# The adaLN modulation sums move from VectorE to ScalarE products and GpSimd adds

## The chip, the cores and the metric

The kernel runs on one core of a Trainium2 chip. In the profile PE is TensorE, DVE is VectorE, ACT is ScalarE, POOL is GpSimd and SP is SyncE, whose queue issues every DMA here. The metric is device time in microseconds (us), the median over runs. All arithmetic is fp32.

## The reference

Two transformer blocks over 256 tokens of width 2048. The first mixes dilated attention and a gated recurrence (HGRN2) and is modulated by a condition vector `c`; the second has stick-breaking attention and its own MLP. The part that matters here is the modulation of the first block:

```python
mod = (jax.nn.silu(c) @ w_ada[l] + b_ada[l])          # [1, 2048] @ [2048, 6 * 2048]
shift1, scale1, gate1, shift2, scale2, gate2 = split(mod, 6)
h = rms_norm(x, norm1_w) * (1 + scale1) + shift1
proj = h @ w_in                                        # 7 * 1024 columns
...                                                    # attention and recurrence
x = x + gate1 * (mix @ w_out)
h2 = rms_norm(x, norm2_w) * (1 + scale2) + shift2
x = x + gate2 * (square(relu(h2 @ w_ff1)) @ w_ff2)
```

It is a product of one row with a matrix of 100 MB. shift1 and scale1 are needed before the first projection; the other four sections, 16 blocks of 512 columns or 64 MB (binary), only after `w_out`.

## The kernel before

Each big matrix product is cut into chunks: 512 rows of a weight by 512 columns, 1 MB, one of the four places of the tile `raw`. For each chunk SP loads `raw` (L355), ACT copies it to `w_hi`, a rounded form (L202, `split_hi`), DVE forms the rest `w_lo = raw - w_hi` (L206, `split_lo`) and PE runs 24 matmuls of 512 columns (L216 to L218). There are four places, so chunk n+4 is split after chunk n has been multiplied.

The projection has 56 chunks. A slot is the step of one chunk: in slot s PE multiplies chunk s, while ACT and DVE split chunk s+4. Slots 0 to 15 and 16 to 31 are two groups of the recurrence, slots 32 to 43 and 44 to 55 two groups of attention. The work that follows a group (the stage) is spread over the slots of the next group: on DVE the recurrence stage updates `bT` and `kT` level by level (L952 to L955) and copies masked scores to `AM` (L973 to L983), the attention stage does a softmax (L1066 to L1079). A tail of slots 56 to 63 holds the last attention stage and the first chunks of `w_out`.

The last four modulation sections are added up in the shadow of this, by pieces of 512 KB. Each slot takes one quarter, that is two pieces. SP loads them into `ada_ring`, four places that lie in the tile X (L366); DVE multiplies a piece [128 x 1024] by the value of silu(c) on each partition and adds it to `ada_acc`, in one scalar_tensor_tensor (L895, and L892 for the first of a block), and counts `ring_used`, for which SP waits before it loads into that place again. After 16 pieces two blocks of 512 columns are done, and `ada_collect` (a transpose L879 and a reduction L881, twice) leaves partial sums in `ada_part` for PE. The slots 7, 15, ..., 63 collect two blocks each. Since SP works in order, the weight load that stands behind a ring load waits with it.

At the end SP waits for all 128 pieces and then loads `x` back into X (L407), and behind that the chunks of `w_out` from the ninth on.

POOL has little to do in this part: `power` (L491) raises [128 x 8] mean squares to -1/2. It waits for DVE (`sum_rdy`), and DVE waits for it (`rstd_rdy`). There is one such job at step 11 of each recurrence stage and one at slots 36, 40, 48 and 52, and one after the tail, in front of the normalisation and the turn of MIX (L264, L253).

```python
for q in (2 * quarter, 2 * quarter + 1):
    k, acc = q % KT, ada_acc[:, q // KT % 2, :, :].rearrange("p c n -> p (c n)")
    dve.wait_ge(ring_in[q % CH], 16 * (q // CH + 1))
    ...
```

## Time and profile before

| | us |
|---|---|
| median of 3 runs (2595.39 to 2598.98) | 2596.66 |
| the profiled execution | 2595.39 |
| its span in the trace | 2593.6 |
| DVE busy over the span | 1674.8 (65%) |
| ACT busy | 991.0 (38%) |
| PE matmul busy | 2361.1 (91%) |
| POOL busy | 62.1 (2%) |

The span is what the trace covers; the execution is 1.8 us longer. The stretch of the 64 slots lies between 137 us and 630 us: the first DVE split of slot 0 starts at 136.8 us, the `power` job behind the tail at 630.1 us.

### The profile page before, as it was taken

The page shows a single profiled execution, that of the slowest core. Times are in us where ns is not written, and L with a number is a line of the kernel's source. Part 1 is how long each engine was busy: PE and PEld are TensorE (multiplying, and loading weights), DVE is VectorE, ACT ScalarE, POOL GpSimd, SP SyncE. Part 2 cuts the span into 40 slices and gives each one's busy share as a digit, 9 for nine tenths or more (in the row PEclk, how much of TensorE's full clock was granted, in tenths as well). Part 3 has the DMA queues.
Part 4 walks back from the last instruction along what each step waited for, and adds up shares of the span by engine and source line. Part 5 has one row for each costly group of instructions (what it writes and reads, how often), then busy time and mean ns, then how long its engine had stood idle before and what let it go on. Part 6 is the DMA issues. An engine that isn't in the chain of part 4 may idle for free.

```text
span 2593.6 us, 27785 instructions
## 1 busy us (share of the span) xinstructions
PE 2361.1 (91%) x10794; PEld 1959.0 (76%) x10794; DVE 1674.8 (65%) x1420; ACT 991.0 (38%) x745; POOL 62.1 (2%) x63
## 2 busy tenths in 40 slices
PE   0498988776899999999999899998999999999999
PEld 0487776565688888888888688887788888888887
DVE  7899898877655555556555855565665555555564
ACT  1143222333343333333343355565343434333432
POOL 0000000000000000000000200000000000000000
PEclk9999998887999999999999999999999999999999
DMA  7898785766545555555555454453455555555553
GB/s 316 330 360 321 248 290 199 251 215 210 165 153 188 194 184 189 193 186 186 194 190 167 139 185 163 146 168 122 152 190 194 192 182 192 188 186 192 191 182 112
DMA packets 232897, 519.13 MB, mean 200 GB/s; under 512 B 9657, under 2 KB 10114, under 8 KB 228226
## 3 DMA queue, kind: packets, MB, share of 16 engines
q1 hardware_dynamic: 232834, 518.27, 59.0%
q8 instruction: 42, 0.69, 0.1%
q14 instruction: 21, 0.17, 0.0%
HBM read 516.14 MB, written 2.10 MB: 200 GB/s over the span
## 4 chain that ended last, share of the span: by engine, by line
PE 74%; DVE 13%; issue 6%; ACT 2%; DMA 2%; DVEq 1%; POOL 1%; POOLq 0%; ACTq 0%; SPq 0%
PE PS L216 23%; PE PS L218 23%; PE PS L217 23%; DVE ada_acc L895 4%; ACT w_hi L202 2%; DVE MS L854 1%; PE PS L1337 1%; DMA ada_raw<-in_w_ada_dram 1%; DVE w_lo L206 1%; DVE GN L292 1%; DMA raw<-in_w_in_dram 1%; POOL rstd L491 1%; PE PS L1370 1%; DVE rt L879 0%; DVE ada_part L881 0%
## 5 line engine op out<-in xcount | busy, mean ns | idle before, releaser
L206 DVE TENSOR_TENSOR w_lo<-raw,w_hi 128x2048 fp32r<-128x2048 f32 x392 | 899.0, 2295 | 788.3 <-ACT w_hi L202 785.6
L202 ACT ACTIVATE w_hi<-raw 128x2048 fp32r<-128x2048 f32 x392 | 749.9, 1915 | 1202.4 <-PE PS L218 1140.6
L216 PE MATMUL PS<-w_hi,A_hi 128*128 128x512 f32 x2112 | 840.1, 398 | 24.4 <-DVE A_lo L300 16.8
L217 PE MATMUL PS<-w_lo,A_hi 128*128 128x512 f32 x2112 | 828.8, 392 | 0.0
L218 PE MATMUL PS<-w_hi,A_lo 128*128 128x512 f32 x2112 | 828.6, 392 | 0.0
L216 PEld LDWEIGHTS PS<-w_hi,A_hi 128*128 128x128 f32 x2112 | 402.2, 190 | 109.1 <-DVE A_lo L300 17.2
L218 PEld LDWEIGHTS PS<-w_hi,A_lo 128*128 128x128 f32 x2112 | 400.5, 190 | 85.0
L217 PEld LDWEIGHTS PS<-w_lo,A_hi 128*128 128x128 f32 x2112 | 401.4, 190 | 81.3 <-issue 0.5
L216 PE MATMUL PS<-w_hi,H_hi 128*128 128x512 f32 x1024 | 402.9, 393 | 0.1
L218 PE MATMUL PS<-w_hi,H_lo 128*128 128x512 f32 x1024 | 399.4, 390 | 0.0
L217 PE MATMUL PS<-w_lo,H_hi 128*128 128x512 f32 x1024 | 398.9, 390 | 0.0
L216 PEld LDWEIGHTS PS<-w_hi,H_hi 128*128 128x128 f32 x1024 | 192.7, 188 | 40.3 <-issue 1.4
L218 PEld LDWEIGHTS PS<-w_hi,H_lo 128*128 128x128 f32 x1024 | 192.5, 188 | 40.4
L217 PEld LDWEIGHTS PS<-w_lo,H_hi 128*128 128x128 f32 x1024 | 192.7, 188 | 39.4 <-issue 0.5
L895 DVE SCALAR_TENSOR_TENSOR ada_acc<-X,sc,ada_acc 128x1024 f32<-128x1024 f32 x120 | 153.8, 1282 | 7.1 <-DVE ada_acc L895 0.3
L1320 PE MATMUL PS<-ones,MS 128*128 128x1 f32 x64 | 13.9, 352 | 89.9 <-DVE MS L854 89.9
L1320 PEld LDWEIGHTS PS<-ones,MS 128*128 128x128 f32 x64 | 13.8, 332 | 90.2 <-issue 58.1
L854 DVE SCALAR_TENSOR_TENSOR MS<-ada_raw,sc,MS 128x2048 f32<-128x2048 f32 x30 | 70.5, 2352 | 3.7 <-DMA ada_raw<-in_w_ada_dram 1.8
L1197 DVE TENSOR_TENSOR ACC<-ACC,PS 128x1024 f32<-128x1024 f32 x60 | 72.9, 1215 | 0.0
L1197 DVE TENSOR_TENSOR X<-X,PS 128x1024 f32<-128x1024 f32 x60 | 72.9, 1214 | 0.0
L491 POOL TENSOR_TENSOR rstd<-ssq,mhalf 128x8 f32<-128x8 f32 x19 | 35.1, 1846 | 1106.2 <-DVE ssq L317 1106.2
L277 ACT ACTIVATE A_hi<-GN 128x512 fp32r<-128x512 f32 x24 | 15.1, 630 | 117.9 <-DVE GN L292 117.9
(248 smaller groups left out, 1143.8 us busy)
## 6 DMA issues: line engine op xcount, KB each, us to landing
raw<-in_w_ff_dram SPq DMA_DIRECT2D x128, 1024.0 KB, 5.1
X<-in_w_ada_dram SPq DMA_DIRECT2D x128, 512.0 KB, 5.6
raw<-in_mlp_w_in_dram SPq DMA_DIRECT2D x64, 1024.0 KB, 5.4
raw<-in_mlp_w_out_dram SPq DMA_DIRECT2D x64, 1024.0 KB, 4.9
...
```

The costliest lines, as they stand in the source:

```text
L202: act.activation(w_hi[:, j, :, :], raw[:, j, :, :], ACT.Copy).then_inc(hi_rdy, 1)
L206: dve.tensor_tensor(w_lo[:, j, :, :], raw[:, j, :, :], w_hi[:, j, :, :].bitcast(F32), ALU.subtract).then_inc(lo_rdy, 1)
L216: pe.matmul(bank(pair + t), h, w_hi[:, j, k, :], start=first, stop=False)
L217: pe.matmul(bank(pair + t), h, w_lo[:, j, k, :], start=False, stop=False)
L218: mm = pe.matmul(bank(pair + t), l, w_hi[:, j, k, :], start=False, stop=last)
L292: ins = dve.tensor_scalar(tmp[:, pos % 2, S * k:S * k + S], bank(banks[pos % len(banks)], S * k, S * k + S), g[:, kt:kt + 1], s[:, kt:kt + ...
L491: pool.tensor_tensor(rstd[:, :], ssq[:, :], mhalf[:, :], ALU.pow).then_inc(rstd_rdy, 1)
L854: ins = dve.scalar_tensor_tensor(out=MS[:, h, :], in0=sl, scalar=sc[:, k:k + 1], in1=MS[:, h, :], op0=ALU.mult, op1=ALU.add)
L895: ins = dve.scalar_tensor_tensor(out=acc, in0=ada_ring[:, q % CH, :], scalar=sc[:, k:k + 1], in1=acc, op0=ALU.mult, op1=ALU.add)
L1197: dve.tensor_tensor(ac, ac, PS[:, b:b + 2, :], ALU.add).then_inc(acc_read, 1)
L1320: mm = pe.matmul(bank(6, KT * h + k, KT * h + k + 1), MS[:, h, k * P:k * P + P], ones[:, 0:1], start=True, stop=True)
L1337: mm = pe.transpose(bank(first_bank + i, P * q, P * q + P), src[:, t, HD * h:HD * (h + 1)], ident[:, :])
```

## The change

The two pieces of a quarter are laid out otherwise: a piece is now two row blocks of one 512 column block, [128 x 2 x 512], so that 8 pieces make a block and each partition is written in two runs of 2 KB in place of one of 4 KB. ACT multiplies each half by its silu(c) value in place, in the ring (`ada_products`, two activations of [128 x 512] a piece). POOL adds the pieces up (`ada_sums`): one add of [128 x 1024] for each piece but the first of a block, and one of [128 x 512] at a block's end that joins the halves, with a drain behind each add. The ring places are given back to SP by POOL, the first two of a block together. DVE keeps the transpose and the reduction, once a block and three slots later. POOL's `power` jobs stand between its adds, in its one queue. Two unused tiles (`to_line_a`, 384 bytes a partition, and `to_line_b`, 352 bytes) are dropped, so the tiles behind them lie at other addresses; X stands ahead of both.

```diff
 def ada_collected(slot):
-    return [slot // 4 - 1, slot // 4] if slot % 8 == 7 else []
+    return [q // 4 for q in ada_quarters(slot - 3) if q % 4 == 3] if slot >= 3 else []
...
         X = sb("X", [P, T, D])
-        to_line_a = sb("to_line_a", [P, 96])
...
-        to_line_b = sb("to_line_b", [P, 88])
...
+            ada_b = a["w_ada"].rearrange("a (k p) (b n) -> p (a k) b n", p=P, n=NC_)
...
                     if q >= CH:
                         sp.wait_ge(ring_used, q - CH + 1)
-                    sp.dma_start(ada_ring[:, q % CH, :], ada_b[:, q % KT, D // NC_ + q // KT, :]).then_inc(ring_in[q % CH], 16)
+                    sp.dma_start(ada_ring[:, q % CH, :, :],
+                                 ada_b[:, 2 * (q % 8):2 * (q % 8) + 2, 2 * D // NC_ + n, :]).then_inc(ring_in[q % CH], 16)
...
+            def ada_sums(quarter):                       # POOL
+                n, j = quarter // 4, quarter % 4
+                acc = ada_acc[:, n % 2, :, :]
+                for q in (2 * quarter, 2 * quarter + 1):
+                    w = ada_ring[:, q % CH, :, :]
+                    pool.wait_ge(prod_rdy, q + 1)
+                    if q % 8 == 0:
+                        continue
+                    if q % 8 == 1:
+                        if n >= 2:
+                            pool.wait_ge(acc_turned, n - 1)
+                        pool.tensor_tensor(acc, ada_ring[:, (q - 1) % CH, :, :], w, ALU.add).then_inc(ring_used, 2)
+                    else:
+                        pool.tensor_tensor(acc, acc, w, ALU.add).then_inc(ring_used, 1)
+                    pool.drain()
+                if j == CH - 1:
+                    pool.tensor_tensor(acc[:, 0, :], acc[:, 0, :], acc[:, 1, :], ALU.add).then_inc(acc_rdy, 1)
...
+                    for quarter in ada_quarters(CH * B0 + s):    # POOL, behind the power of the slot
+                        ada_sums(quarter)
+            for slot in range(CH * OUT0, ADA_SLOTS - 1):
+                for quarter in ada_quarters(slot):
+                    ada_sums(quarter)
             power(done)
+            for quarter in ada_quarters(ADA_SLOTS - 1):
+                ada_sums(quarter)
             power(done + 1)
...
+            def ada_products(quarter):                   # ACT
+                for q in (2 * quarter, 2 * quarter + 1):
+                    act.wait_ge(ring_in[q % CH], 16 * (q // CH + 1))
+                    for c in range(2):
+                        k, w = 2 * (q % 8) + c, ada_ring[:, q % CH, c, :]
+                        ins = act.activation(w, w, ACT.Copy, scale=sc[:, k:k + 1])
+                    ins.then_inc(prod_rdy, 1)
...
                     split_hi(act, B0 + s // CH + 1, s % CH)
+                    for quarter in ada_quarters(CH * B0 + s):
+                        ada_products(quarter)
...
-                dve.transpose(rtf, ada_acc[:, n // 2 % 2, n % 2, :])
+                dve.wait_ge(acc_rdy, n + 1)
+                dve.transpose(rtf, ada_acc[:, n % 2, 0, :]).then_inc(acc_turned, 1)
...
-                        ins = dve.scalar_tensor_tensor(out=acc, in0=ada_ring[:, q % CH, :], scalar=sc[:, k:k + 1],
-                                                       in1=acc, op0=ALU.mult, op1=ALU.add)
-                    ins.then_inc(ring_used, 1)
...
                 split_lo(dve, OUT0 + 3, j)
+                if j == 1:
+                    ada_collect(ADA_BLOCKS - 1)
```

On DVE, in the first slots of the second recurrence group (slots 14 to 16), this stood in a row before:

```order
L206 TENSOR_TENSOR w_lo<-raw,w_hi 128x2048
L895 SCALAR_TENSOR_TENSOR ada_acc<-X,sc,ada_acc 128x1024 x2
L206 TENSOR_TENSOR w_lo<-raw,w_hi 128x2048
L895 SCALAR_TENSOR_TENSOR ada_acc<-X,sc,ada_acc 128x1024 x2
L879 STREAM_TRANSPOSE rt<-ada_acc 128x512
L881 TENSOR_REDUCE ada_part<-rt 128x16
L879 STREAM_TRANSPOSE rt<-ada_acc 128x512
L881 TENSOR_REDUCE ada_part<-rt 128x16
L206 TENSOR_TENSOR w_lo<-raw,w_hi 128x2048
L892 TENSOR_SCALAR ada_acc<-X,sc 128x1024
L895 SCALAR_TENSOR_TENSOR ada_acc<-X,sc,ada_acc 128x1024
```

And this stands there now, up to slot 18 (L204 is the split, L920 and L922 the collection, L974 to L977 the update of `bT` and `kT`):

```order
L204 TENSOR_TENSOR w_lo<-raw,w_hi 128x2048
L920 STREAM_TRANSPOSE rt<-ada_acc 128x512
L922 TENSOR_REDUCE ada_part<-rt 128x16
L204 TENSOR_TENSOR w_lo<-raw,w_hi 128x2048 x2
L982 TENSOR_TENSOR GN<-PS,GN 128x1024
L995 TENSOR_TENSOR AM<-PS,ident 128x1024
L204 TENSOR_TENSOR w_lo<-raw,w_hi 128x2048
L974 TENSOR_TENSOR bT<-bT,E 128x512
L975 TENSOR_TENSOR kT<-kT,E 128x512
L977 TENSOR_TENSOR MIX<-E 128x512
L1005 COPY_PREDICATED AM<-lv_mask,PS 128x1024
```

Two of the instructions of a slot are gone from DVE; the splits and the updates follow each other directly.

On POOL there was one row for all nine `power` jobs (L491, x9). At the end of the tail its queue now reads (L505 and L507 the adds of [128 x 1024], L510 the joining add):

```order
L505 TENSOR_TENSOR ada_acc<-X 128x1024 [waits prod_rdy,acc_turned]
L507 TENSOR_TENSOR ada_acc<-ada_acc,X 128x1024 [waits prod_rdy] x4
L491 TENSOR_TENSOR rstd<-ssq,mhalf 128x8 [waits sum_rdy]
L507 TENSOR_TENSOR ada_acc<-ada_acc,X 128x1024 [waits prod_rdy] x2
L510 TENSOR_TENSOR ada_acc<-ada_acc 128x512
L491 TENSOR_TENSOR rstd<-ssq,mhalf 128x8 [waits sum_rdy]
```

The two adds of the last quarter stand behind the `power` job that closes the tail, and with them the last two counts of `ring_used`.

On ACT the first two slots now read as follows; before, only the L200 rows (L202 there) stood in them:

```order
L560 ACTIVATE X<-X,sc 128x512 [waits ring_in0]
L560 ACTIVATE X<-X,sc 128x512
L560 ACTIVATE X<-X,sc 128x512 [waits ring_in1]
L560 ACTIVATE X<-X,sc 128x512
L200 ACTIVATE w_hi<-raw 128x2048 [waits chunk_done,raw_in1]
L560 ACTIVATE X<-X,sc 128x512 [waits ring_in2]
```

The split of the next chunk stands behind the products of this slot's quarter, and these wait for the ring.

## Rows read from the trace of the kernel before

**Rows 1.** The page's chain that ended last, shares of the span by line

```profile
PE PS L216 23%; PE PS L218 23%; PE PS L217 23%; DVE ada_acc L895 4%; ACT w_hi L202 2%; DVE MS L854 1%; PE PS L1337 1%; DMA ada_raw<-in_w_ada_dram 1%; DVE w_lo L206 1%; DVE GN L292 1%; DMA raw<-in_w_in_dram 1%; POOL rstd L491 1%; PE PS L1370 1%; DVE rt L879 0%; DVE ada_part L881 0%
```

**Rows 2.** Windows: length; busy PE, PEld, DVE, ACT, POOL; PEclk, DMA share, GB/s

```profile
137.00:227.00 90.00, 90.00 (x421) 75.18 (x420) 84.34 (x63) 35.59 (x23) 0.00 (x0) 1.00 0.97 362
227.00:317.00 90.00, 74.83 (x382) 62.95 (x381) 78.17 (x72) 22.96 (x15) 0.21 (x1) 0.94 0.77 256
317.00:387.00 70.00, 62.43 (x311) 52.90 (x310) 63.67 (x56) 21.90 (x13) 1.43 (x1) 0.95 0.84 288
387.00:430.00 43.00, 30.53 (x147) 25.70 (x146) 36.61 (x48) 8.55 (x5) 3.61 (x1) 0.86 0.62 209
430.00:498.00 68.00, 55.44 (x258) 46.14 (x258) 54.95 (x68) 22.56 (x21) 5.25 (x2) 0.90 0.71 251
498.00:536.00 38.00, 29.55 (x124) 23.95 (x124) 29.28 (x50) 10.96 (x12) 1.64 (x1) 0.86 0.61 207
536.00:630.00 94.00, 65.91 (x305) 54.30 (x303) 77.94 (x117) 24.11 (x30) 1.64 (x1) 0.83 0.58 197
sum 493.00, PE 408.69 PEld 341.12 DVE 424.95 ACT 146.62 POOL 13.77; mean PE 58.38 PEld 48.73 DVE 60.71 ACT 20.95 POOL 1.97
```

**Rows 3.** Groups of DVE from 137 to 630 us; busy us, mean ns, idle before

```profile
L895 DVE SCALAR_TENSOR_TENSOR ada_acc<-X,sc,ada_acc 128x1024 f32<-128x1024 f32 x120 | 153.8, 1282 | 7.1 <-DVE ada_acc L895 0.3
L206 DVE TENSOR_TENSOR w_lo<-raw,w_hi 128x2048 fp32r<-128x2048 f32 x60 | 137.4, 2290 | 34.8 <-ACT w_hi L202 32.6
L881 DVE TENSOR_REDUCE ada_part<-rt 128x16 f32<-128x512 f32 x16 | 11.0, 686 | 1.2
L953 DVE TENSOR_TENSOR kT<-kT,MIX 128x512 f32<-128x512 f32 x12 | 8.2, 685 | 0.0
```

**Rows 4.** Timeline of POOL: two late adds, and two power jobs; start, length

```profile
316.79 1.64 POOL L491 TENSOR_TENSOR rstd<-ssq,mhalf 128x8 f32<-128x8 f32 x1 [289.11 <-DVE ssq L317]
387.05 3.61 POOL L491 TENSOR_TENSOR rstd<-ssq,mhalf 128x8 f32<-128x8 f32 x1 [68.62 <-DVE ssq L317]
...
1429.45 2.35 POOL L510 TENSOR_TENSOR ACC<-ACC,SQ 128x1024 f32<-128x1024 f32 x1 [6.35 <-DVE ACC L1236]
1431.94 2.60 POOL L513 TENSOR_TENSOR X<-X,ACC 128x1024 f32<-128x1024 f32 x1
```

**Rows 5.** Timeline of DVE beside these, and a square without a neighbour

```profile
386.88 2.28 DVE L206 TENSOR_TENSOR w_lo<-raw,w_hi 128x2048 fp32r<-128x2048 f32 x1
...
1429.50 2.84 DVE L765 CUSTOM_DVE_ANT_0 rt<-X 128x512 f32<-128x512 f32 x1
...
1468.33 0.69 DVE L765 CUSTOM_DVE_ANT_0 rt<-X 128x512 f32<-128x512 f32 x1 [0.58 <-issue]
```

**Rows 6.** Timeline of ACT: a split behind a chunk, and four scaled copies

```profile
328.22 1.92 ACT L202 ACTIVATE w_hi<-raw 128x2048 fp32r<-128x2048 f32 x1 [3.53 <-PE PS L218]
...
631.76 2.56 ACT L264 ACTIVATE MIX<-MIX,rstd 128x512 f32<-128x512 f32 x4 [13.42 <-POOL rstd L491]
```

**Rows 7.** Waits of SP's queue and of ACT, 137 to 630 us; total, times, longest

```profile
SPq L366 <- DVE ada_acc L895: 334.7, 116, 12.9
ACT w_hi L202 <- DMA raw<-in_w_in_dram: 61.8, 17, 7.1
```

**Rows 8.** Windows with DMA saturated, and with weights of 2 KB rows only

```profile
150.00:200.00 50.00, 50.00 (x227) 41.48 (x226) 45.95 (x33) 22.93 (x16) 0.00 (x0) 1.00 1.01 385
850.00:900.00 50.00, 50.00 (x226) 41.50 (x225) 27.42 (x15) 19.22 (x12) 0.00 (x0) 1.00 0.58 190
```

**Rows 9.** Timeline of DVE and of SP at the end of the tail

```profile
642.17 4.49 DVE L206 TENSOR_TENSOR w_lo<-raw,w_hi 128x2048 fp32r<-128x2048 f32 x2 [1.11 <-ACT w_hi L202]
647.38 0.17 DVE L862 TENSOR_TENSOR mod<-PS,colA 128x16 f32<-128x16 f32 x1 [0.72 <-PE PS L1329]
...
622.78 0.38 SPq L407 DMA_DIRECT2D X<-in_x_dram  x1
```

**Rows 10.** Timeline of PE: the 16 matmuls of one level

```profile
249.55 1.95 PE L1370 MATMUL PS<-bT,kT 128*128 128x128 f32 x16
```

More of the change, by code:

```diff
@@ L153, in build @@
         RE, SQ = sb("RE", [P, T, NC_]), sb("SQ", [P, T, NC_])
-        ada_ring = X[:, :, :].rearrange("p t (h n) -> p (t h) n", n=2 * NC_)
+        ada_ring = X[:, :, :].rearrange("p t (h c n) -> p (t h) c n", c=2, n=NC_)
         DT = ada_acc[:, 1, :, :]
@@ L172, in build @@
         ring_in = [sem(f"ring_in{j}") for j in range(CH)]
-        parts_rdy = sem("parts_rdy")
-        ring_used, sel_rdy, mod_mm, mod_rdy = (sem(n) for n in ("ring_used", "sel_rdy", "mod_mm", "mod_rdy"))
+        parts_rdy, prod_rdy, acc_rdy = sem("parts_rdy"), sem("prod_rdy"), sem("acc_rdy")
+        ring_used, acc_turned, sel_rdy, mod_mm, mod_rdy = (sem(n) for n in ("ring_used", "acc_turned", "sel_rdy", "mod_mm", "mod_rdy"))
         sum_rdy, rstd_rdy = sem("sum_rdy"), sem("rstd_rdy")
@@ L363, in ada_load @@
                 for q in (2 * quarter, 2 * quarter + 1):
+                    n = q // 8
                     if q >= CH:
                         sp.wait_ge(ring_used, q - CH + 1)
-                    sp.dma_start(ada_ring[:, q % CH, :], ada_b[:, q % KT, D // NC_ + q // KT, :]).then_inc(ring_in[q % CH], 16)
+                    sp.dma_start(ada_ring[:, q % CH, :, :],
+                                 ada_b[:, 2 * (q % 8):2 * (q % 8) + 2, 2 * D // NC_ + n, :]).then_inc(ring_in[q % CH], 16)
             w_in = a["w_in"].rearrange("a (j k p) n -> p (a j) k n", j=CH, p=P)
@@ L648, in tail @@
                         split_hi(act, B + 1 + (s - 3) // CH, (s - 3) % CH)
+                    if turn == 1:
+                        for quarter in ada_quarters(CH * OUT0 + s - 2):
+                            ada_products(quarter)
             tail(AT_GROUPS - 1, OUT0 - 3, False, 1, EARLY1, OUT0, CH)
@@ L884, in ada_collect @@
                 d()
-            def ada_sums(quarter):
-                for q in (2 * quarter, 2 * quarter + 1):
-                    k, acc = q % KT, ada_acc[:, q // KT % 2, :, :].rearrange("p c n -> p (c n)")
-                    dve.wait_ge(ring_in[q % CH], 16 * (q // CH + 1))
-                    if k == 0:
-                        ins = dve.tensor_scalar(acc, ada_ring[:, q % CH, :], sc[:, k:k + 1], None, ALU.mult)
-                    else:
-                        dve.wait_ge(ring_used, q)
-                        ins = dve.scalar_tensor_tensor(out=acc, in0=ada_ring[:, q % CH, :], scalar=sc[:, k:k + 1],
-                                                       in1=acc, op0=ALU.mult, op1=ALU.add)
-                    ins.then_inc(ring_used, 1)
             def selector(Z):
@@ L908, in selector @@
                 ins.then_inc(sel_rdy, 1)
-            def ada_slot(slot):
-                for quarter in ada_quarters(slot):
-                    ada_sums(quarter)
-                for done in ada_collected(slot):
-                    ada_collect(done)
             def wide(tile):
@@ L1103, in _ @@
                         split_lo(dve, B0 + s // CH + 1, s % CH)
-                    ada_slot(CH * B0 + s)
+                    for done in ada_collected(CH * B0 + s):
+                        ada_collect(done)
             def tail(n, stick, col, turn, g_, steps, banks, B, splits):
@@ L1113, in tail @@
                     if turn == 1:
-                        ada_slot(CH * OUT0 + s - 2)
+                        for done in ada_collected(CH * OUT0 + s - 2):
+                            ada_collect(done)
                 d()
```

1 line of the change is left out of this document (removed).

## The prediction

> **What bounds the kernel now.** I read the page's chain of waits first. Behind PE's matmuls the sums of this change (L895) are its largest piece, 4% of the span or some 104 us [rows 1]. So the removed work does stand on the path, in part. Next I cut the 64 slots at the places where a `power` job stands, since there POOL and DVE must meet [rows 2]. In the first stretch (slots 0 to 15) PE is busy for all of its 90 us, DVE for 84, and DMA has a share of 0.97: three limits at once. In the rest PE falls to 70 to 90% of each stretch and its granted clock to 0.83 to 0.95, while DVE stays at 77 to 91%: there DVE sets the pace, with the chains between DVE, ACT and PE. The groups of DVE give the size: 120 passes L895 of 1282 ns, 154 us, beside 60 splits of 2290 ns [rows 3]. After 630 us nothing of this is left, so at most the 493 us of the seven stretches can shrink, and not below PE's 409 us.
>
> **What leaves DVE.** 153.8 us of L895, and eight first passes (L892) that I put at half the price of an L895, as a pass with one tile to read: 5 us. Together 2.5 us a slot. The collections stay 16 in number (0.69 us for the reduction, as much for the transpose); once a block instead of twice in one slot is worth nothing.
>
> **What comes to ACT.** Four scaled copies of [128 x 512] take 2.56 us [rows 6], so 64 slots cost 164 us beside ACT's 147 busy us in 493 [rows 2]: 63% full, no bound by itself. A slot on ACT is then a split of 1.92 and 2.56, under the 5.45 us in which PE does a chunk when it is never idle: ACT's 3.53 us of waiting for it and the split of 1.92 behind that. I cost it at 0; it is covered by PE's chunk, and if the ring is late, ACT's next split is late by as much.
>
> **What comes to POOL, and the port.** The late adds of [128 x 1024] are the same operation: 2.35 us alone, 2.49 from start to start [rows 4]. 112 of them and 16 of half size are 112 x 2.49 + 16 x 1.25 = 299 us, which would fit in 493 us. But the two timelines show that they don't run beside DVE freely. A DVE square that reads two operands from SBUF takes 0.69 us alone [rows 5]; the one that starts 0.05 us after POOL's multiplication takes 2.84 and ends (1432.34) 0.54 after POOL has ended (1431.80). POOL's add in turn, issued while that square was finishing, took 2.60 and ended 2.20 after it. And the `power` job at 387.05, 0.17 us behind the start of a split, took 3.61 instead of 1.64: it sat out the split [rows 4, 5]. So the two engines take turns for the whole length of an instruction, at 2.20 us a POOL add and 2.15 a split (2.29 less the 0.15 hidden in the wait). DVE operations that take one input from PSUM (the masked copies, the evacuations) I take as free of it.
>
> The Trainium skill says the same in "SBUF — State Buffer", section "Who interferes with whom": an exclusive lock, held for the full instruction, between GpSimd and a DVE operation with two SBUF inputs, and the one that starts first blocks the other. The trace agrees, by the 2.84 against 0.69 us above. Taken alone that rule speaks against the change: an L895 of 1.28 us is exchanged for a 2.20 us hold of the same port.
>
> **The sum of port time.** A slot needs one split, 2.15, and (7 x 2.20 + 1.1)/4 = 4.13 of POOL, with some 0.1 lost between the pair: 6.4 us. To this come DVE's other operations with two SBUF inputs: in each recurrence stage 7 levels of `bT`, `kT` at 0.6 each and the totals, 10 us a stage (0.69 each by the row, 0.6 from start to start) [rows 3]; some 3 us of rope and norm weights a head norm, 1.2 us each for the gated product and for bT, 0.7 a softmax. By stretch, before -> my value:
>
> - slots 0 to 15: port 16 x 6.4 + 2 = 104; POOL may end a slot behind, 102. Before 90: +12. PE could do it in 16 x 5.45 = 87 and DMA is the other bound, see below.
> - slots 16 to 26: 70 + 10 = 80, PE busy 75; before 90; both near each other, so 86: -4.
> - slots 27 to 35: 58 + 7 = 65, PE 62; before 70; 69: -1.
> - slots 36 to 39: 26 + 8 = 34, PE 31; before 43; 37: -6.
> - slots 40 to 47: 51 + 7 = 58, PE 55; before 68; 62.5: -5.5.
> - slots 48 to 51: 26 + 4 = 30, PE 30; before 38; 34.5: -3.5.
> - slots 52 to 63, eight splits: 12 x 4.25 + 17 + 8 = 76, PE 66; before 94; 88: -6.
>
> Where port and PE are near each other I added 3 to 12 us for the chains. Sum: -14.
>
> **The `power` jobs** now stand behind the sums of the slot before: DVE asks for rstd and POOL first ends its adds. 0 if POOL has caught up, a slot's 4.4 us if not, seven times: 0 to 31 us. Most of it is port time counted already; I take +3.
>
> **The end of the tail.** The last two adds come behind the closing `power`. Before, SP loaded `x` at 622.78, before that job (630.1), and the ninth chunk of `w_out` behind it [rows 9]. Now the load goes out some 7 us after the job starts, 15 us later than before. 4 MB (x and two chunks) at 385 GB/s [rows 8] take 11 us, so the second split that stood at 644.4 comes at about 650 and the modulation behind it (647.38) 5.5 us later. PE still has a chunk of 5.4 to do: +3 us, between 0 and 8.
>
> **DMA.** Pieces of 512 KB arrive in 2 KB runs instead of 4 KB. Mixed traffic moves 385 GB/s when saturated; the weight rows of 2 KB alone make 190 GB/s at a share of 0.58, 328 at full share [rows 8]. A slot's 2.1 MB would take 5.4 or 6.4 us: at the low end just the port's 6.4, so in slots 0 to 15 it adds between 0 and some 6 us; I take 0, as it runs beside the port. SP already waits for the ring 116 times [rows 7], and the places now come back later (split, products, turn at the port), so a late POOL turns into late weights: ACT waited 61.8 us for them already.
>
> **The dropped tiles** shift all but X by 384 bytes, the last ones by 736. No row shows two alignments. The one stretch where a slower DMA write would count is the first 100 us; between 0 and +3 us, 0 taken. The Trainium skill ("DMA: Bandwidth & Descriptors", section "How a descriptor splits into AXI transactions") counts an additional transaction for a descriptor that starts off a 256 byte boundary: 33 for 32 in an 8 KB row, 3%, an estimate of 2.5 us over 80 us; no run here shows it yet.
>
> Total -14 + 3 + 3 = -8: 2595.39 - 8 = 2587.4 for a run like the profiled one; the median lies 1.3 us above it, so **2588 us**.
>
> **Rivals.**
>
> *The adds fall into gaps.* If POOL's turns meet DVE in its PSUM operations and its waits, DVE is 159 us lighter and only PE and the chains bind. Stretch by stretch down to 3 to 5 us over PE's busy time, but only 3 us in the first: -3 -10 -4 -8 -9 -5 -16 +3 = -52, and I allow for half the chains: 2552 us. For it: DVE is idle or in PSUM work 3 us a slot. Against it: 6.4 of port time in slots of 7.7 us leave no gaps.
>
> *DVE is held longer than it was relieved* (slower). The place is the slots with `bT`/`kT` updates and slots 0 to 15. POOL waits while the split runs, takes the port at its end, and `bT` waits 2.2; if POOL gets in again between `bT` and `kT`, 2.2 more. The update then ends 1.9 + 2.2 + 2.2 + 0.6 + 2.2 + 0.6 = 9.7 us after the chunk; before it was 1.9 + 2.2 + 2.6 + 1.2 = 8. It decides from 2.5 us of holding a slot on; held for both adds it is 4.4, 1.9 too much. In 14 update slots that is +24, slots 0 to 15 at 6.6 make +15, the power jobs +10, the tail +5, against -22 in the attention stretches: +32, or 2629 at the most regular; half of it in most slots gives 2612. For it: ACT's first product is ready 1.3 us after the split begins, so POOL always stands ready when the split ends. Against it: a PE-paced slot of 7.4 us (5.45 and the 1.95 of a level [rows 10]) has room for one of the two.
>
> *DMA and the ring set the pace.* The port is shared well, but 2 KB runs and late places hold the weights at 6.4 us a slot wherever PE could do 5.4: +16 in the first 16 slots, +5 in slots 27 to 31, -21 in the rest, 0 in sum: 2597 us. Against it: shares of 0.58 to 0.84 behind slot 15 [rows 2].
>
> **How the numbers follow.** Forecast case (2576 to 2598) 0.42, gaps 0.15, held longer 0.30, DMA and ring 0.13. A measurement tells about 0.2%, 5.2 us, from no change. Faster by more than that: 0.42 x 0.7 + 0.15 + 0.02 = 0.46; slower: 0.30 x 0.95 + 0.42 x 0.08 + 0.13 x 0.4 = 0.37; within: 0.17. Range: from 2556, near the second case, to 2624; the forecast case alone is 2576 to 2598.
>
> **What would show it.** L895 gone; POOL at 300 busy us or more, its adds well over 2.35 us on average; the splits of DVE in slots 0 to 55 at a mean above 2.29 us and up to 4.5; the first 16 slots over 100 us long; the windows from 387 to 630 us shorter, with a higher granted clock. It would be wrong if the splits stay at 2.29 (then gaps), if the second stretch grows (then held longer), or if ACT's wait for the ring or for `raw` stands at the top (then DMA). After the tail all windows should be the same.

## The result

| | us |
|---|---|
| before, median of the runs beside it | 2596.14 |
| changed, median of 4 runs (2634.06 to 2637.08) | 2636.36 |
| ratio, 95% interval | 1.0157 [1.0145, 1.0170] |
| span of its profiled execution (before 2593.6) | 2636.4 |

The change makes the kernel 40 us slower. The forecast was 2588 us and the range ended at 2624: the time lies outside it. The sums have left DVE, as meant, and yet DVE's busy time over the whole kernel fell by only 24 us, from 1674.8 to 1650.5. The page of the changed kernel, busy times and chain (chain by line, L214 to L216 are the matmuls, L204 the split):

```profile
PE 2389.5 (91%) x10794; PEld 1963.7 (74%) x10794; DVE 1650.5 (63%) x1292; ACT 1150.4 (44%) x1001; POOL 451.2 (17%) x191
...
PE 73%; DVE 8%; POOLq 7%; issue 3%; DMA 3%; ACT 3%; DVEq 2%; POOL 1%; ACTq 0%; SPq 0%
```

L895's 4% [rows 1] has gone from the chain, and POOL's queue stands there with 7%. PE is busy for 28 us longer than before with the same 10794 matmuls. Of these, 21 us lie behind the tail (1872.73 against 1851.47, windows below), where no work of the sums is left. That points at a second cause.

**Where the time went.** The `power` jobs again cut the program. Their starts before are 316.79, 387.05, 430.23, 498.43, 536.16, 630.09 and 706.05. The windows between those of the changed kernel (columns as in [rows 2]):

```profile
137.00:227.00 90.00, 76.76 (x339) 63.18 (x338) 57.18 (x25) 67.72 (x78) 83.24 (x26) 0.92 0.86 303
240.60:339.16 98.56, 82.96 (x411) 69.76 (x410) 83.43 (x51) 52.08 (x61) 72.25 (x25) 0.93 0.72 249
339.16:411.77 72.61, 62.61 (x305) 52.56 (x304) 67.52 (x38) 45.20 (x52) 62.86 (x21) 0.93 0.81 280
411.77:457.96 46.19, 31.02 (x147) 26.11 (x146) 37.99 (x38) 15.81 (x18) 24.83 (x10) 0.82 0.52 182
457.96:523.83 65.87, 54.91 (x256) 45.49 (x255) 52.92 (x53) 43.91 (x57) 52.13 (x18) 0.92 0.72 242
523.83:559.49 35.66, 28.65 (x121) 23.27 (x120) 25.66 (x43) 20.50 (x28) 26.31 (x9) 0.88 0.71 235
559.49:646.98 87.49, 66.10 (x304) 54.68 (x303) 62.38 (x90) 52.27 (x75) 62.59 (x22) 0.85 0.58 196
728.27:2636.00 1907.73, 1872.73 (x8424) 1535.07 (x8424) 1090.13 (x779) 789.66 (x576) 41.42 (x21) 0.99 0.53 173
```

In the first 90 us PE was busy all the time at a granted clock of 1.00 [rows 2]; now it is busy for 77 at 0.92, and POOL for 83. Up to the first `power` job PE is idle for 13.2 + 15.6 us, where it was 0 + 15.2 before, and its busy time is 7.5 us longer (172.1 us against 164.6) at a granted clock of 0.93 in place of 0.97. Slot 16's split starts at 240.60 against 227.43. The last window, which has no work of the change in it, was 1887.55 us long before. The stretches, before and after, in us:

| stretch | before | after | difference | forecast |
|---|---|---|---|---|
| start to slot 0's split | 136.9 | 138.2 | +1.3 | 0 |
| slots 0 to 15 | 90.5 | 102.4 | +11.9 | +12 |
| slots 16 to 26 | 89.4 | 98.6 | +9.2 | -4 |
| slots 27 to 35 | 70.3 | 72.6 | +2.3 | -1 |
| slots 36 to 39 | 43.2 | 46.2 | +3.0 | -6 |
| slots 40 to 47 | 68.2 | 65.9 | -2.3 | -5.5 |
| slots 48 to 51 | 37.7 | 35.7 | -2.1 | -3.5 |
| slots 52 to 63 | 93.9 | 87.5 | -6.4 | -6 |
| end of the tail, to the next job | 76.0 | 81.3 | +5.3 | +3 |
| from 706.05 / 728.27 to the end | 1887.6 | 1908.1 | +20.6 | 0 |

Slot 16's split is a mark of DVE and not of PE, so the border between the second and the third row is soft; e1 and e6 below, the same program up to the tail, differ by 1.5 and 2.8 us in these two rows.

**DVE and POOL at the port.** Groups of the changed kernel from 137 to 650 us (busy, mean ns, idle before):

```profile
L204 DVE TENSOR_TENSOR w_lo<-raw,w_hi 128x2048 fp32r<-128x2048 f32 x61 | 192.2, 3152 | 77.0 <-ACT w_hi L200 75.1
L974 DVE TENSOR_TENSOR bT<-bT,MIX 128x512 f32<-128x512 f32 x12 | 22.2, 1846 | 1.3
L975 DVE TENSOR_TENSOR kT<-kT,MIX 128x512 f32<-128x512 f32 x12 | 20.1, 1672 | 0.0
L1005 DVE COPY_PREDICATED AM<-lv_mask,PS 128x1024 f32<-128x1024 uint8 x10 | 13.1, 1308 | 0.0
L1093 DVE TENSOR_SCALAR nmx<-mx 128x2 f32<-128x2 f32 x8 | 5.0, 629 | 0.6
L507 POOL TENSOR_TENSOR ada_acc<-ada_acc,X 128x1024 f32<-128x1024 f32 x95 | 304.9, 3209 | 82.4 <-ACT X L560 71.7 <-issue 10.6
L505 POOL TENSOR_TENSOR ada_acc<-X 128x1024 f32<-128x1024 f32 x16 | 49.3, 3082 | 126.9 <-ACT X L560 126.9
```

The split has gone from 2290 to 3152 ns, `kT` from 685 to 1672 [rows 3], and an add stands at 3209 where it takes 2.35 us alone [rows 4]. The masked copy L1005, which reads PSUM, is unchanged (1301 before). A wait at the port does not appear as idle time: it is inside the duration of the instruction. How it goes in one update slot (start, length):

```profile
247.28 2.79 DVE L204 TENSOR_TENSOR w_lo<-raw,w_hi 128x2048 fp32r<-128x2048 f32 x1 [0.62 <-ACT w_hi L200]
250.16 2.67 DVE L974 TENSOR_TENSOR bT<-bT,E 128x512 f32<-128x512 f32 x1
252.75 2.83 DVE L975 TENSOR_TENSOR kT<-kT,E 128x512 f32<-128x512 f32 x1
255.50 2.85 DVE L977 TENSOR_TENSOR MIX<-E 128x512 f32<-128x512 f32 x1
258.27 1.31 DVE L1005 COPY_PREDICATED AM<-lv_mask,PS 128x1024 f32<-128x1024 uint8 x1
...
247.89 4.39 POOL L505 TENSOR_TENSOR ada_acc<-X 128x1024 f32<-128x1024 f32 x1
252.43 2.59 POOL L507 TENSOR_TENSOR ada_acc<-ada_acc,X 128x1024 f32<-128x1024 f32 x1 [0.16 <-issue]
255.18 2.61 POOL L507 TENSOR_TENSOR ada_acc<-ada_acc,X 128x1024 f32<-128x1024 f32 x1 [0.16 <-issue]
257.95 2.64 POOL L507 TENSOR_TENSOR ada_acc<-ada_acc,X 128x1024 f32<-128x1024 f32 x1 [0.16 <-issue]
```

In this slot one add gets in between any two DVE instructions with two SBUF operands: `bT` and `kT` and the totals take 2.7 to 2.9 us each in place of 0.69. That is the picture that the slower rival drew. It is the extreme case: over the other 12 updates `bT` and `kT` take 1.85 and 1.67 us on the mean. Who waits for it (total, times, longest; 137 to 650 us):

```profile
DVE w_lo L204 <- ACT w_hi L200: 75.1, 29, 7.3
PE PS L1396 <- DVE kT L975: 33.4, 9, 11.1
PE PS L214 <- ACT qT L576: 13.2, 1, 13.2
ACT X L560 <- DMA X<-in_w_ada_dram: 24.2, 24, 2.7
ACT w_hi L200 <- DMA raw<-in_w_in_dram: 21.2, 17, 2.3
```

PE's wait for `kT` was 25.5 us before. The wait for `qT` is new, and it is all of PE's idle time in slots 0 to 15. PE went on with chunks that were split already until it needed the PSUM banks that ACT's copy to `qT` empties. That copy stands in ACT's queue behind the products before it. Slot 11 in the changed kernel (start, length):

```profile
200.41 2.34 POOL L507 TENSOR_TENSOR ada_acc<-ada_acc,X 128x1024 f32<-128x1024 f32 x1 [0.16 <-issue]
200.67 4.24 DVE L204 TENSOR_TENSOR w_lo<-raw,w_hi 128x2048 fp32r<-128x2048 f32 x1 [2.62 <-ACT w_hi L200]
200.83 1.33 ACT L560 ACTIVATE X<-X,sc 128x512 f32<-128x512 f32 x2 [0.19 <-DMA X<-in_w_ada_dram]
202.59 1.33 ACT L560 ACTIVATE X<-X,sc 128x512 f32<-128x512 f32 x2 [0.43 <-DMA X<-in_w_ada_dram]
203.84 1.06 ACT L576 ACTIVATE qT<-PS 128x512 f32<-128x512 f32 x2
```

It began at 188.57 us before and at 203.84 now. The way is a ring: POOL's adds and the split share the port, so two adds take 6.85 us from start to start (196.06 to 202.91), POOL gives the places of the ring back late, the load into them comes late, ACT's product waits for the load, and ACT's next split and `qT` stand behind the product. In e4 below, with products and ring but no adds, PE's wait for `qT` is 1.5 us.

ACT's wait for the weights has fallen from 61.8 [rows 7] to 21.2 us: DMA by itself is not what holds the kernel.

### The profile page after: what moved, and what is told of

Read it like the earlier page. It is cut to its first block, busy times and chain, and to the rows that moved or that the text cites. A ratio compares the mean times of both kernels' runs of the same rounds, so it can differ in the third digit from the quotient of the medians.

```text
span 2636.4 us, 28063 instructions
## 1 busy us (share of the span) xinstructions
PE 2389.5 (91%) x10794; PEld 1963.7 (74%) x10794; DVE 1650.5 (63%) x1292; ACT 1150.4 (44%) x1001; POOL 451.2 (17%) x191
## 4 chain that ended last, share of the span: by engine, by line
PE 73%; DVE 8%; POOLq 7%; issue 3%; DMA 3%; ACT 3%; DVEq 2%; POOL 1%; ACTq 0%; SPq 0%
PE PS L215 23%; PE PS L214 23%; PE PS L216 23%; POOLq L508 7%; DMA ada_raw<-in_w_ada_dram 2%; DVE w_lo L204 2%; PE PS L1363 1%; ACT w_hi L200 1%; DVE MS L894 1%; DVE bT L974 1%; DVE GN L290 1%; DVEq L1006 1%; POOL rstd L491 1%; DMA raw<-in_w_out_dram 0%; DVE E L1097 0%
## 5 line engine op out<-in xcount | busy, mean ns | idle before, releaser
L204 DVE TENSOR_TENSOR w_lo<-raw,w_hi 128x2048 fp32r<-128x2048 f32 x392 | 950.4, 2426 | 854.7 <-ACT w_hi L200 852.1
L200 ACT ACTIVATE w_hi<-raw 128x2048 fp32r<-128x2048 f32 x392 | 750.1, 1915 | 1117.4 <-PE PS L216 1087.4
L214 PE MATMUL PS<-w_hi,A_hi 128*128 128x512 f32 x2112 | 843.9, 400 | 33.5 <-ACT qT L576 13.2
L216 PE MATMUL PS<-w_hi,A_lo 128*128 128x512 f32 x2112 | 831.7, 394 | 0.0
L214 PEld LDWEIGHTS PS<-w_hi,A_hi 128*128 128x128 f32 x2112 | 403.8, 191 | 119.7 <-ACT qT L576 13.7
L216 PEld LDWEIGHTS PS<-w_hi,A_lo 128*128 128x128 f32 x2112 | 402.6, 191 | 86.1
L214 PE MATMUL PS<-w_hi,H_hi 128*128 128x512 f32 x1024 | 406.8, 397 | 0.0
L215 PE MATMUL PS<-w_lo,H_hi 128*128 128x512 f32 x1024 | 406.2, 397 | 0.0
L216 PE MATMUL PS<-w_hi,H_lo 128*128 128x512 f32 x1024 | 404.7, 395 | 0.0
L507 POOL TENSOR_TENSOR ada_acc<-ada_acc,X 128x1024 f32<-128x1024 f32 x96 | 307.2, 3200 | 82.5 <-ACT X L560 71.7
L214 PEld LDWEIGHTS PS<-w_hi,H_hi 128*128 128x128 f32 x1024 | 192.5, 188 | 47.4 <-issue 1.1
L216 PEld LDWEIGHTS PS<-w_hi,H_lo 128*128 128x128 f32 x1024 | 192.3, 188 | 45.5
L560 ACT ACTIVATE X<-X,sc 128x512 f32<-128x512 f32 x256 | 165.3, 710 | 24.3 <-DMA X<-in_w_ada_dram 24.2
L491 POOL TENSOR_TENSOR rstd<-ssq,mhalf 128x8 f32<-128x8 f32 x19 | 37.1, 1954 | 527.4 <-DVE ssq L315 527.4
```

What stands on the lines that cost most here:

```text
L200: act.activation(w_hi[:, j, :, :], raw[:, j, :, :], ACT.Copy).then_inc(hi_rdy, 1)
L204: dve.tensor_tensor(w_lo[:, j, :, :], raw[:, j, :, :], w_hi[:, j, :, :].bitcast(F32), ALU.subtract).then_inc(lo_rdy, 1)
L214: pe.matmul(bank(pair + t), h, w_hi[:, j, k, :], start=first, stop=False)
L215: pe.matmul(bank(pair + t), h, w_lo[:, j, k, :], start=False, stop=False)
L216: mm = pe.matmul(bank(pair + t), l, w_hi[:, j, k, :], start=False, stop=last)
L491: pool.tensor_tensor(rstd[:, :], ssq[:, :], mhalf[:, :], ALU.pow).then_inc(rstd_rdy, 1)
```

## The experiments

"Both tiles" means `to_line_a` and `to_line_b`. Each kernel is the changed one or the one before, with the edit shown. A chunk of 24 matmuls is called up or down after the MLP product it belongs to (weights A or H). Their periods were read from the starts of ACT's splits between 900 and 1000 us; before, both take 5.44 us, in the changed kernel up takes 5.44 and down 5.60.

**Both tiles, with and without the sums.** The changed kernel with both tiles back (e1), and the one before without them (e2):

```diff
+        to_line_a = sb("to_line_a", [P, 96])      # e1: changed kernel + these; e2: kernel before - these
+        to_line_b = sb("to_line_b", [P, 88])
```

> The changed kernel with both unused tiles put back, so that every tile lies where it lay before the change. Theory A (two causes: the shared port costs some 22 us up to the end of the tail, the shifted tiles some 20 us in the two MLPs): 2616 us (2611 to 2621), the down chunks of the MLPs back from 5.60 to 5.44 us, the tail still ending at 647 us. Rival B (the MLPs are slower because of something the sums leave behind, not of addresses): 2636 us, down chunks at 5.60. Rival C (addresses cost in the first 650 us too): under 2608 us.

> The kernel before with the two unused tiles dropped and nothing else. Theory A: 2616 us (2612 to 2620), all of it in the down chunks, 128 x 0.155 = 20 us. Rival B: 2596 us, no change. Rival C: over 2622 us, with a longer stretch up to 630 us.

Measured: e1 2614.86 us, 1.0064 [1.0047, 1.0081]; e2 2617.86 us, 1.0082 [1.0065, 1.0098]. The 40 us are two halves of about 19 and 21. In e1 the part behind the tail is back at its old length, in PE's busy time too (windows of before and of e1):

```profile
706.05:2593.60 1887.55, 1851.47 (x8424) 1534.15 (x8424) 1089.39 (x779) 789.87 (x576) 41.87 (x21) 0.99 0.54 175
```

```profile
724.18:2611.70 1887.52, 1851.39 (x8424) 1534.01 (x8424) 1090.16 (x779) 789.85 (x576) 41.43 (x21) 0.99 0.53 175
```

e2's down chunks take 5.60 us, as the changed kernel's do: 128 of them x 0.155 = 20 us. Its first part was 5 us longer too in the profile (first job at 321.63 us). But e1 and e6, which are the same up to the tail, differ by as much there (337.48 and 342.50), so nothing is made of it.

**e3: One small tile** of 32 bytes ahead of MIX and H_hi in the changed kernel.

```diff
+        to_line_b = sb("to_line_b", [P, 8])
```

> The changed kernel with one filler of 32 bytes ahead of MIX (to_line_b at 8 floats, to_line_a not put back), so that the H tiles start at a multiple of 64 bytes, but not of 512. If 64 bytes are what the weight loads of PE need: 2616 us and down chunks at 5.44 us. If it is 512 bytes: 2636 us and 5.60 us. Something between would speak for a cost by the distance to the boundary.

Measured: 2624.73 us, 1.0109 [1.0092, 1.0126], down chunks 5.50 us: between the two. So it is the address of something, and not only whether it is a multiple of 64 bytes. The runs e10, e12 to e15 go on with it.

**e4: No reads on POOL**: both tiles, each add replaced by two memsets of the same tile.

```diff
-                        pool.tensor_tensor(acc, acc, w, ALU.add).then_inc(ring_used, 1)
+                        pool.memset(acc, 0.0)
+                        pool.drain()
+                        pool.memset(acc, 0.0).then_inc(ring_used, 1)
```

> With both filler tiles. Each of POOL's adds is replaced by two fills of ada_acc with zeros, so POOL reads nothing from SBUF and the sums are left out (shift2, scale2 and both gates become the bias alone); the products on ACT, the ring, the counts and the order on POOL stay. Theory A (the port is the cause): DVE's splits go back to 2.29 us and bT and kT to 0.69, the tail ends under 610 us, total 2545 to 2575 us. Rival D (the cost is the longer way of a piece, load, product on ACT, POOL's queue in front of the power jobs): the tail still ends at 635 us or later, total over 2600 us.

Measured: 2532.70 us, 0.9755 [0.9739, 0.9772]. The edit leaves the sums out. ACT's products, the ring and the order of the queues are all still there, and two fills take about 2.2 us from start to start, near the 2.49 us of an add, so POOL is kept about as long. The products and the ring by themselves therefore hold up nothing that matters, and 2614.86 - 2532.70 = 82 us of e1 come with the adds' reads. DVE without the sums would be worth 64 us against before; the port takes back more than that. DVE from 137 to 650 us in e4:

```profile
L206 DVE TENSOR_TENSOR w_lo<-raw,w_hi 128x2048 fp32r<-128x2048 f32 x71 | 162.7, 2291 | 136.4 <-ACT w_hi L202 135.7
L981 DVE TENSOR_TENSOR kT<-kT,MIX 128x512 f32<-128x512 f32 x12 | 8.2, 685 | 0.0
```

**e5: 2 KB runs on the kernel before.**

```diff
-                    sp.dma_start(ada_ring[:, q % CH, :], ada_b[:, q % KT, D // NC_ + q // KT, :]).then_inc(ring_in[q % CH], 16)
+                    sp.dma_start(ada_ring[:, q % CH, :].rearrange("p (c n) -> p c n", c=2),
+                                 ada_b[:, 2 * (q % 8):2 * (q % 8) + 2, 2 * D // NC_ + q // 8, :]).then_inc(ring_in[q % CH], 16)
```

> The kernel before with one thing changed: the pieces of the modulation weights are loaded as two row blocks of one 512 column block, in runs of 2 KB as in the changed kernel. VectorE sums them as before, so the values summed are other ones than the reference wants. Theory (port and addresses): the runs cost nothing that the path sees, 2594 to 2601 us, the first `power` job within 2 us of 316.8. Rival (DMA): the loads bind in slots 0 to 15, where the DMA share was 0.97, and the first `power` job comes 5 to 15 us later; 2602 us or more.

Measured: 2597.61 us, 1.0003 [0.9993, 1.0012]; the first `power` job at 317.66. The layout of the loads costs nothing that these runs can tell. (The values summed are not the reference's; the work is the same.)

**e6: The last adds ahead of the closing `power` job.**

```diff
-            power(done)
             for quarter in ada_quarters(ADA_SLOTS - 1):
                 ada_sums(quarter)
+            power(done)
```

> The changed kernel with both unused tiles back (e1_pads, 2614.9 us) and the adds of the last quarter ahead of the closing `power` job, so that the last two ring places are counted, and `x` is loaded, before DVE has closed the tail. Theory (the load of x is late): the 3 to 5 us that the end of the tail had lost come back, 2608 to 2612. Rival (the tail's end is late because DVE and MIX's turn are late, not the load): 2613 to 2617.

Measured: 2616.70 us, 1.0073 [1.0057, 1.0088]: as e1. The end of the tail did get shorter, 74.5 us against 78.9, but the stretch ahead of it longer, 92.6 against 87.5, since the job now waits for the adds. The load of `x` is late, and to bring it forward costs as much in another place. The time lies in the rival's range, the place is the theory's: the end of the tail was late by the load, and nothing was won by it.

**e7: Half-size adds.**

```diff
-                        pool.tensor_tensor(acc, acc, w, ALU.add).then_inc(ring_used, 1)
+                        for c in range(2):
+                            ins = pool.tensor_tensor(acc[:, c, :], acc[:, c, :], w[:, c, :], ALU.add)
+                        ins.then_inc(ring_used, 1)
```

> The changed kernel with both unused tiles back, and each GpSimd add of [128 x 1024] issued as two of [128 x 512], with the one drain behind both. Theory 1 (what hurts is the length of one turn: bT, kT and MIX each wait for one whole add): their mean falls from about 1.8 to 1.3 us or less and the first 27 slots shorten by 8 to 20 us: 2590 to 2607. Theory 2 (what hurts is the total time in which GpSimd holds the port): the sum of turns is the same or, with more starts, larger: 2612 to 2625.

Measured: 2612.82 us, 1.0058 [1.0043, 1.0074], 2 us under e1 with intervals that overlap. The groups, POOL's and DVE's:

```profile
L512 POOL TENSOR_TENSOR ada_acc<-ada_acc,X 128x512 f32<-128x512 f32 x192 | 333.2, 1756 | 62.7 <-ACT X L566 51.6 <-issue 11.1
L206 DVE TENSOR_TENSOR w_lo<-raw,w_hi 128x2048 fp32r<-128x2048 f32 x61 | 167.8, 2752 | 107.5 <-ACT w_hi L202 105.9
L981 DVE TENSOR_TENSOR kT<-kT,MIX 128x512 f32<-128x512 f32 x12 | 19.0, 1585 | 0.0
L980 DVE TENSOR_TENSOR bT<-bT,MIX 128x512 f32<-128x512 f32 x12 | 16.2, 1350 | 1.3 <-PE PS L1402 0.2
```

A single turn is shorter (split 2752 for 3185 ns in e1, `bT` 1350 for 1835, but `kT` 1585 for 1492), and POOL's total longer. The time is theory 2's. The stretches show both theories at work: slots 16 to 26, with the updates, took 94.1 us for e1's 99.1, and slots 0 to 15, where POOL never rests, 107.4 for 102.0. The same program differed by up to 2.8 us there (e1 and e6), so the sizes are rough. The length of a turn matters in the chains of updates and the total where POOL is full; here the two cancel.

**e11: One operand on POOL**: both tiles, each add replaced by a copy.

```diff
-                        pool.tensor_tensor(acc, acc, w, ALU.add).then_inc(ring_used, 1)
+                        pool.tensor_copy(acc, w).then_inc(ring_used, 1)
```

> The changed kernel with both unused tiles back and each GpSimd add of [128 x 1024] replaced by a copy of the newest piece into the accumulator, which reads one operand in place of two; the sums are left out by it. e4_memset, which read nothing, took 2532.7 us; e1_pads with the adds 2614.9. Theory 1 (any GpSimd operation that reads SBUF holds the port, for its length): the copies are shorter than the adds but splits still sit them out: split mean 2.5 us or more, 2550 to 2600. Theory 2 (only two operands hold it): splits at 2.29, 2528 to 2540.

Measured: 2538.01 us, 0.9774 [0.9759, 0.9789]. Neither expectation fits whole. Time and split mean (2336 ns) are near theory 2; but the timeline shows theory 1's mechanism:

```profile
228.36 2.29 DVE L206 TENSOR_TENSOR w_lo<-raw,w_hi 128x2048 fp32r<-128x2048 f32 x1 [2.24 <-ACT w_hi L202]
230.75 1.35 DVE L976 TENSOR_TENSOR bT<-bT,E 128x512 f32<-128x512 f32 x1
232.02 1.52 DVE L977 TENSOR_TENSOR kT<-kT,E 128x512 f32<-128x512 f32 x1
...
229.62 3.38 POOL L509 COPY ada_acc<-X 128x1024 f32<-128x1024 f32 x2 [4.81 <-ACT X L562]
```

A copy alone takes 1.04 us:

```profile
223.77 1.04 POOL L507 COPY ada_acc<-X 128x1024 f32<-128x1024 f32 x1 [2.25 <-ACT X L562]
```

The two at 229.62 sat out the rest of the split, and `bT` and `kT` then waited for one copy each. So an operation that reads one operand holds the port too, for its 1.04 us; the add with two holds it for about 2.2. At 2.1 us a slot in place of 4.1 the price falls from 82 to 5 us (2538.01 - 2532.70). So the price of the port is not in proportion to the time it is held. That a slot has room for some sum, and that what lies beyond it is on the path, is my reading; only these two sums were measured, and with one operand a turn is shorter too.

**e8: The hybrid.** Both tiles; DVE sums blocks 0 to 9 as before (slots 0 to 39), ACT and POOL the last six (slots 40 to 63), where the table above shows gains. The last adds stand ahead of the closing job.

```diff
+BY_DVE = 10
 def ada_sums(quarter):                       # POOL; ada_products(quarter) on ACT returns likewise
+                if n < BY_DVE:
+                    return
...
+                        if n == BY_DVE:
+                            pool.wait_ge(ring_used, 8 * BY_DVE)
+                        pool.wait_ge(acc_turned, max(n - 1, BY_DVE))
```

> Both unused tiles kept; the first ten blocks (slots 0 to 39) summed by VectorE with the loads as before, the last six (slots 40 to 63) by ScalarE's products and GpSimd's adds, their last quarter ahead of the closing `power` job. In the changed kernel slots 40 to 63 were 10.8 us shorter than before. Theory (those stretches gain because bT/kT updates are rare there and DVE was the bound): about 2596 - 10.8, with up to 4 us lost again at the end of the tail: 2584 to 2591. Rival (the gain in these slots was only a catching up on what the first 40 had lost): 2593 to 2600.

Measured: 2589.56 us, 0.9966 [0.9954, 0.9978]: 7 us faster than before (0.3%, the interval leaves out 1) and 47 than the changed kernel, the fastest here that computes everything. Slots 43 to 47 took 43.4 us (e1 43.5, before 45.7) and slots 48 to 51 35.5 (35.7 in both e1 and the changed kernel, 37.7 before): the gains in the attention stretches are real and no catching up. The last stretch is 93.0, as long as before, and the end of the tail 74.6, which is e6's exchange again.

> As e8_hybrid (2589.6 us, ratio 0.9966), with two changes: the eleventh block (slots 40 to 43) is also summed by VectorE, in its two halves, and the last quarter's adds stand behind the closing `power` job again, as in the changed kernel. Theory (in slots 40 to 42 the hybrid was 1.2 us slower than before, and with the last quarter ahead of the job its tail's end was 1.1 us slower than with it behind): 2586 to 2589. Rival (the difference lies in the noise of a profile): 2589 to 2592.

e9 gives the eleventh block to DVE too and keeps the old order at the tail. Measured: 2594.01 us, 0.9993 [0.9984, 1.0002]. Both expectations miss. Slots 43 to 47 took 45.3 us (e8 43.4, before 45.7) and slots 48 to 51 36.8 (e8 35.5): with POOL's part starting four slots later, most of the gain in these two stretches is gone, and nothing comes in slots 40 to 42 for it (23.3; e8 23.7, before 22.5). Why the start costs that much was not followed further.

**Which address it is.** PE streams w (w_hi, w_lo) and loads A or H as its weights. Four more kernels and e3 move these tiles against each other:

```diff
 e10: changed kernel        + to_line_b = sb("to_line_b", [P, 24])
 e12: kernel before         - to_line_a;  to_line_b 88 -> 184        (H stays, A and w move)
 e13: kernel before         to_line_a 96 -> 136                      (all move by 160 bytes)
 e14: kernel before         to_line_b goes between A_lo and raw      (A, H stay, w moves by 352)
 e15: kernel before         to_line_b 88 -> 120                      (only H moves, by 128)
```

> The changed kernel with one unused tile of 96 bytes ahead of MIX and H_hi, so that H_hi starts at 169856 = 128 x 1327, while all tiles before it stay as in the changed kernel. e3_pad32 had it at a multiple of 64 and took 5.50 us a down chunk, e1_pads at a multiple of 512 and 5.44. Theory 1 (what counts is a start at a multiple of 128 bytes): 5.44 us a chunk, 2614 to 2618. Theory 2 (it must be a multiple of 512, or a tile ahead of H counts): 5.50, 2622 to 2627.

> The kernel before without to_line_a and with to_line_b larger by as much: A_hi, A_lo, raw, w_hi and w_lo start 384 bytes lower (17536 for A_hi), while MIX, H_hi and all behind stay where they were. e2_nopads, which moved both, lost 21.5 us, of which about 17 to 20 in the MLPs and, in its profile, 5 in slots 0 to 26. Theory 1 (only the start of H_hi and H_lo counts): 2594 to 2599 and 5.44 us a chunk in both kinds. Theory 2 (the starts of raw and w_hi cost in the first stretch too): 2600 to 2603, the first `power` job at 320 us or later.

> The kernel before with to_line_a larger by 160 bytes, so that every tile behind X starts 160 bytes later, none at a multiple of 64 any more, and their distances from each other are the same. Theory R (what counts is the distance between the tile that PE loads as weights, A or H, and the tile w that it streams, modulo 256 bytes; 0 here as before): 5.44 us in all chunks and 2594 to 2599 us. Theory S (each tile's own start counts): down chunks at 5.58 to 5.60, perhaps up chunks too: 2612 us or more.

> The kernel before with to_line_b taken from its place ahead of MIX and put between A_lo and raw: raw, w_hi and w_lo start 352 bytes later, A_hi, A_lo, MIX and H_hi stay where they were. The distance of both A and H from w is then 160 bytes modulo 512, as that of H alone was in the changed kernel. Theory R: now the up chunks and the chunks of the projection slow down as well, 5.60 us against 5.44, in all about 1.03 times where PE sets the pace: 2630 to 2650 us. Theory S (H's own start, or something only in the down chunks): 2594 to 2599, or 2614 to 2618 with only down chunks slow.

> The kernel before with to_line_b larger by 128 bytes: only MIX, H_hi and the tiles behind them move, and H_hi still starts at a multiple of 128. Theory R: the distance of H from w is 128 modulo 256, close to that of e12_front_moved: down chunks at 5.58 us, 2610 to 2616. Theory S' (a start at a multiple of 128 bytes is enough, as e10_h128 could be read): 5.44, 2594 to 2599.

The distance is the start of the weight tile less the start of w_hi, modulo 256 bytes. The times of e10 and e3 hold the price of the sums as well, some 19 us, the others do not:

| kernel | A | H | up, us | down, us | time, us | ratio, interval |
|---|---|---|---|---|---|---|
| before | 0 | 0 | 5.44 | 5.44 | 2596 | 1 |
| e13 | 0 | 0 | 5.44 | 5.44 | 2598.0 | 1.0005 [0.9996, 1.0015] |
| e10 (changed, H moved) | 0 | 0 | 5.44 | 5.44 | 2617.4 | 1.0083 [1.0068, 1.0098] |
| e3 (changed, H moved) | 0 | 192 | 5.44 | 5.50 | 2624.7 | 1.0109 [1.0092, 1.0126] |
| e15 | 0 | 128 | 5.44 | 5.58 | 2614.9 | 1.0070 [1.0053, 1.0087] |
| e12 | 0 | 128 | 5.44 | 5.58 | 2613.8 | 1.0063 [1.0047, 1.0078] |
| e2 (the same in the changed kernel) | 0 | 160 | 5.44 | 5.60 | 2617.9 | 1.0082 [1.0065, 1.0098] |
| e14 | 160 | 160 | 5.60 | 5.60 | 2648.0 | 1.0198 [1.0181, 1.0215] |

Theory R stands in all three runs made to tell it apart: e13 moves every tile off its line and loses nothing, e15 moves H alone and loses 18 us though H still starts at a multiple of 128, and e14 makes the up chunks slow as well. Before them, e10 came out as "a start at a multiple of 128" said, and e12 missed both of its expectations: it lost 17 us with H at its old address. e15 rules the multiple of 128 out. e14's size was put at 2630 to 2650, it came at its upper end. PE's groups from 1000 to 1200 us, of before, and below of e14:

```profile
L217 PE MATMUL PS<-w_lo,A_hi 128*128 128x512 f32 x147 | 57.2, 389 | 0.0
L217 PE MATMUL PS<-w_lo,H_hi 128*128 128x512 f32 x143 | 55.6, 389 | 0.0
```

```profile
L217 PE MATMUL PS<-w_lo,H_hi 128*128 128x512 f32 x151 | 59.5, 394 | 0.0
L217 PE MATMUL PS<-w_lo,A_hi 128*128 128x512 f32 x129 | 50.8, 394 | 0.0
```

By these groups a matmul is 5 ns longer (3 to 10 ns over the six groups of chunk matmuls), and by the chunk's time they start 233 ns apart in place of 227. What in the chip does this was not measured. It fits a conflict between the two reads that PE makes at once, of the streamed operand and of the next weights; that is argued, not shown.

## Why the prediction was wrong

**The dropped tiles: the first step that failed.** They were taken at 0, with +3 as the upper end, for a slower DMA write in the first 100 us. They cost about 21 us, on PE, 128 down chunks at 0.155. The prediction asked only who writes the tiles, not who reads them. No row of before shows two distances. But PE's 2361 busy us, 23% of the span for each of three lines [rows 1], are the place where a per cent weighs 24 us, and no bound was put there. The Trainium skill ("SBUF — State Buffer", section "Who interferes with whom") gives PE two independent read ports, one for the moving operand and one for the weight load, and says that PE never waits on anyone. By that rule the distance could not matter; e14 and e15 do not agree, at 5.60 and 5.58 us a chunk against 5.44.

**The update slots: the second step that failed, and by more (-11 forecast, +14.5 measured).** Slots 16 to 26 were forecast at -4 and came at +9.2, slots 27 to 35 at +2.3 for -1, slots 36 to 39 at +3.0 for -6. The port, its turns, POOL's 2.2 us a turn and the sum of 6.4 us a slot were right. What was wrong is how the sum was put against the time: "80 port, PE 75, near each other, so 86". POOL gets in at seams between two DVE operations, so `bT`, `kT` and the totals of one update stretch from 2 us to as much as 8 [timeline above], and PE's next level waits behind `kT`. Between the second and the last group of PE's `bT`/`kT` matmuls in the first recurrence stage, six steps, a step took 9.0 us before, 9.8 in the changed kernel, 9.3 in e7 with half turns and 7.5 in e4, where the forecast's 86 us are 7.8 a slot. So the allowance for the chains was too small. It does not explain the whole of these slots: in slots 16 to 26 PE's wait for `kT` grew by only 2 us (10.3 to 12.3), and PE came into them further behind (259 matmuls of chunks in the trace of that stretch against 239, an estimate of 4.5 us at 0.227 each). How the 9.2 us divide was not measured. This was the slower rival's place and mechanism. Its parts were +24 in the update slots, +15 in slots 0 to 15, +10 at the `power` jobs, +5 at the tail and -22 in the attention stretches; measured they are +14.5, +11.9, about 0, +5.3 and -10.8. It had its chance of 0.30, and its 2612 is near e1, the kernel with only this cause, at 2614.9; but +10 came at about 0 and -22 at -10.8, so that nearness is partly luck.

**Which operations wait.** Only those with two SBUF operands were counted. The negation of two maxima (L1093, one operand, [128 x 2]) went from 169 to 629 ns, and the scaling of the squares (L315, [128 x 8]) from 172 to 735; together about 7 us, on the chain of the softmax and the norms. The Trainium skill ("SBUF — State Buffer", section "Who interferes with whom") says that tensor_scalar can take the pair of ports shared with GpSimd in its two-port modes. The trace agrees: in e4, where POOL only writes, L1093's counterpart still takes 416 ns while the splits are back at 2291. That these two wait for the port is read from this comparison; no run takes them apart. They were missed in the sum.

**What was right.** Slots 0 to 15 at +12 (measured +11.9, 6.4 us a slot as summed, with POOL busy for 96 of the 102 us), slots 52 to 63 at -6 (-6.4), the end of the tail at +3 within 0 to 8 (+5.3). The 2 KB runs at 0 (e5: 1.0003), the slower write into shifted tiles at 0 (e13, with every tile behind X off a 256 byte boundary: 1.0005, at most 4 us by its interval), ACT's products at 0 by themselves (e4), with the remark that a late ring makes ACT's next split late, which is how the delay reached PE. The `power` jobs behind the sums at +3: five of the seven found POOL idle, for 10.5 us in all, so this is nearer 0. The total of the steps other than the tiles was -8, and e1 shows +19: even without the tiles the forecast had the wrong sign.

**The rivals.** "Gaps" at 2552 is what e11 and e4 look like, with 2.1 us or nothing held a slot; at 4.1 it did not come. "DMA and the ring" falls as a cause of its own with e5 and with ACT's shorter wait for weights; the ring is the way by which the port's delay travels in slots 0 to 15.
